# When the weight ring is refilled during the gather of expert rows

## The edit

`give_back` no longer waits for the last gather. SyncE issues the six loads into the ring as soon as TensorE has used the last lent row (row 5 of 512 in layer 0, row 8 of 256 in layer 1, counted from 0). Nothing else differs.

```diff
-    def give_back(self, k, sp, s, last_landed):
+    def give_back(self, k, sp, s):
 
         sp.wait_ge(s.summed, self.count)
-        sp.wait_ge(*last_landed)
         for u in self.units:
             for v in (u, u + 1):
                 load_unit(k, sp, v + RING)
...
         @block.sync
         def _(sp):
-            early.give_back(k, sp, s, landing(N - 1))
+            early.give_back(k, sp, s)
```

## What the kernel has to compute

```python
def peer_ffn(h, wq, subkeys, u, v):
    ...
    eidx = jnp.take_along_axis(cidx, pos, axis=-1)       # 8 heads x 16 experts for each token
    gate = jax.nn.softmax(top, axis=-1).astype(h.dtype)
    ...
    def block(args):
        hk, ek, gk = args                                 # 128 tokens
        act = jax.nn.gelu(jnp.einsum('ted,td->te', u[ek], hk), approximate=False)
        return jnp.einsum('te,ted->td', gk * act, v[ek])
```

## Baseline

| what | before |
|---|---|
| time, median of three runs | 4414.42 us |
| profiled execution / its span | 4411.01 us / 4409.2 us |
| busy: PE, DVE, ACT, POOL | 86%, 64%, 42%, 21% of the span |
| software queue (the gathers) | 805.36 MB, 44.4% of 16 engines' span |
| hardware queue (weights and the rest) | 334.65 MB, 24.4% of 16 engines' span |
| first dot product of an experts stage, last one | layer 0: 523.2 us, 1810.1 us; layer 1: about 2129 us, 2764.9 us |
| moved over 700 to 1100 us, DMA share | 419 GB/s, 1.01 |
| moved over 1500 to 1790 us, DMA share | 415 GB/s, 1.01 |
| moved over 2400 to 2600 us, DMA share | 418 GB/s, 1.01 |
| after layer 1: first ring load issued, first weight cast | 2764.97 us, 2786.03 us |

### One profiled run, no edit

How to read it: one execution, slowest core, us unless ns; L and a number is a source line. 1 busy time by engine, 2 the same in 40 slices (tenths; PEclk the granted TensorE clock), 3 DMA queues, 4 the chain that set the end, 5 groups by cost and what they waited for, 6 DMA issues and landing times. The chain is left out here.

```text
span 4409.2 us, 59825 instructions
## 1 busy us (share of the span) xinstructions
PE 3777.7 (86%) x22067; PEld 2744.3 (62%) x22067; DVE 2801.4 (64%) x5912; ACT 1843.4 (42%) x4240; POOL 926.4 (21%) x862
## 2 busy tenths in 40 slices
PE   7978987777777777798877777899989999999999
PEld 5867732332232322587532222789989998899899
DVE  4465576666666766566776765566566575565665
ACT  5353233333333333455333333555444454445553
POOL 0011144444444444101444443000010002000000
PEclk9999999999999999998999999999999999999999
DMA  5275499999999999532899999425534551355265
GB/s 203 91 267 178 174 419 421 420 420 414 417 412 416 418 412 413 222 115 81 343 421 421 419 415 417 152 86 169 164 108 133 170 158 49 92 172 160 86 173 153
DMA packets 205748, 1143.83 MB, mean 259 GB/s; under 512 B 24064, under 2 KB 25600, under 8 KB 106640
## 3 DMA queue, kind: packets, MB, share of 16 engines
q0 software_dynamic: 110592, 805.36, 44.4%
q1 hardware_dynamic: 94864, 334.65, 24.4%
HBM read 1138.87 MB, written 1.05 MB: 259 GB/s over the span
## 5 line engine op out<-in xcount | busy, mean ns | idle before, releaser
L449 PE MATMUL bank<-x_high,w_high 128*128 128x272 f32 (+3 forms) x3464 | 1060.8, 306 | 11.1 <-DVE w_low L519 7.2
L449 PE MATMUL bank<-x_high,w_low 128*128 128x272 f32 (+3 forms) x3464 | 1046.9, 302 | 0.0
L449 PE MATMUL bank<-x_low,w_high 128*128 128x272 f32 (+3 forms) x3464 | 1044.1, 301 | 0.0
L476 ACT CAST w_high<-ring 128x1024 fp32r<-128x1024 f32 (+2 forms) x541 | 554.6, 1029 | 844.6 <-PE bank L449 809.6
L1686 PE MATMUL bank<-early_rows,diag 128*128 128x512 f32 x1536 | 732.3, 615 | 194.5 <-ACT diag L1745 194.2
L519 DVE TENSOR_TENSOR w_low<-ring,w_high 128x1024 fp32r<-128x1024 f32 (+2 forms) x541 | 647.1, 1198 | 312.3 <-ACT w_high L476 310.5
L449 PEld LDWEIGHTS bank<-x_high,w_high 128*128 128x128 f32 (+1 forms) x3464 | 652.8, 188 | 40.7 <-DVE w_low L519 10.6
L1686 PEld LDWEIGHTS bank<-early_rows,diag 128*128 128x128 f32 x1536 | 286.1, 194 | 624.4 <-ACT diag L1745 319.3
L449 PEld LDWEIGHTS bank<-x_low,w_high 128*128 128x128 f32 (+1 forms) x3464 | 653.6, 189 | 20.5
L449 PEld LDWEIGHTS bank<-x_high,w_low 128*128 128x128 f32 (+1 forms) x3464 | 652.7, 188 | 20.0
L1789 DVE CUSTOM_DVE_ANT_0 junk<-early_rows,hT 128x1024 f32<-128x1024 f32 x384 | 470.2, 1224 | 242.2 <-DMA early_rows<-in_peer_uv,expert 232.1
(11 more groups left out here) (444 smaller groups left out, 4970.2 us busy)
## 6 DMA issues: line engine op xcount, KB each, us to landing
ring<-in_w_gate_up SPq DMA_DIRECT2D x176, 512.0 KB, 3.7
ring<-in_w_mod SPq DMA_DIRECT2D x80, 512.0 KB, 6.6
ring<-in_w_in SPq DMA_DIRECT2D x64, 512.0 KB, 3.7
ring<-in_fox_w_in SPq DMA_DIRECT2D x64, 512.0 KB, 3.7
ring<-in_w_down SPq DMA_DIRECT2D x64, 512.0 KB, 3.5
ring<-in_peer_wq SPq DMA_DIRECT2D x32, 512.0 KB, 3.7
ring<-in_gdn_w_in SPq DMA_DIRECT2D x32, 512.0 KB, 3.7
ring<-in_w_down SPq DMA_DIRECT2D x32, 384.0 KB, 3.7
```

The source lines that it names most:

```text
L449: last = pe.matmul(k.bank[c % outs_banks][0:m, 0:nt], w[:, slot, cols], xx[:, t, t0:t0 + nt], start=(t == 0 and n_pass == 0), stop=(t == c ...
L476: act.copy(k.w_high[:, made % SPLIT, 0:width(made)], k.ring[:, made % RING, 0:width(made)]).then_inc(k.high_made, 1)
```

## Forecast, written ahead of the run

The prediction took the DMA engines to bound the kernel where the change acts: 8.0 and 6.9 us of loads, 14.9 - 3.4 = 11.5 us, 4414.4 + 11.5 = 4426 us. It gave 8 chances in 10 for 4417 to 4431 us.

## Timing with the edit

The edit hardly moved the run time (+0.22%).

The changed kernel took 4425.56 us (median of 21 runs, 4417.13 to 4434.24). The kernel before, timed 21 times beside it, took 4415.96 us (4411.65 to 4422.83). The ratio is 1.0022, with a 95% interval of 1.0016 to 1.0028: about 10 us slower, and clear of chance. Single runs of either kernel differ by more than that, so the length of a stage in the trace says more here than one total.

The account below looks back on a forecast made before the run.

Parts of the forecast that it names:

- No gain at the ends of the stages: Behind both experts stages: earlier ring loads gain nothing, as after layer 0 the first cast has no idle time before it.
- The gross price of the loads, 14.9 us: In both experts stages: 3.15 MB and about 2.69 MB at about 392 GB/s delay later gathers by 8.0 and 6.9 us.
- Less what idle DMA time takes in, 3.4 us: Early in the experts stages, while VectorE still chooses experts: loads fill idle DMA time, taking 3.4 us off the delay.
- The rival, landed rows that cover the delay so that nothing remains: Early in each stage: landed rows cover the delay, loads slip into gaps, only noise remains, 4415 us; within 0.2% chance 0.28.

## Review

### Why the prediction was right

The main cause first. The change lets SyncE load 5.84 MB of weights early in the two experts stages (at row 5 of 512 and row 8 of 256; a row is one gathered expert for each token) instead of behind them. The length of a stage is taken here from its first dot product to ScalarE's table load behind it. Through nearly all of such a stage the 16 DMA engines are full (share 1.01, 415 to 421 GB/s), and the gathers of expert rows set its length. The loads are 3.15 MB in layer 0's stage and 2.69 MB in layer 1's; before, they ran after the last gather, when the engines had nothing else to do. Every later gather is delayed, and the stages grew by 6.2 and 4.4 us, 10.6 us in all, against a measured total of about 10 us. The proof is a kernel that moved nothing and only added loads of the same bytes at the same moment: its stages grew by 5.0 and 4.8 us. With a sixteenth of the bytes the total stayed at a ratio of 1.0003; its stages came out at -0.6 and +2.3 us, and a stage in which nothing at all was changed came out at +1.6 us, so single stage lengths are good to about 2 us.

- **No gain at the ends of the stages.** This held. The forecast took it from the first cast, the step that reads the loaded weights: after layer 0 it had no idle time in front of it. The first 137 us behind layer 0's stage took 137.57 us before and 137.55 us after, and the first cast after layer 1 came 13.94 us after the stage's table load in either. That cast does have 3.64 us of idle time in front of it, which the forecast did not say ("the same"), but TensorE's instruction queue ended it and no load. The wait that was removed was SyncE's alone: before, the loads after layer 0 had landed by 1820 us, and the norm that runs ahead of the dense stage kept the cast until 1826.75 us.
- **The gross price of the loads, 14.9 us** (5.84 MB at 392 GB/s, the rate of such loads without gathers beside them). This held. In a kernel that issues the same loads only when TensorE has used row 63 of each stage, where nothing is idle, the stages grew by 8.0 and 6.8 us, and within the trace the dot products fell back by 8.1 and 6.6 us across the loads. The rate beside the gathers was 416 GB/s, by which it would be 14.0 us; these lengths don't tell the two apart, and that 14.9 us came out to the tenth is chance.
- **Less what idle DMA time takes in, 3.4 us.** This was a guess more than a sum. Two stretches of 5 us gave 1.5 us, or 2.8 us by the rates, "neighbouring stretches may double it", and no row gives 3.4. Against the loads at row 63, the change had 1.8 us less in layer 0 and 2.5 us less in layer 1, 4.3 us. With it the sum would have been 10.6 and not 11.5 us. As these lengths are good to about 2 us, 3.4 and 4.3 us can't be told apart. The bytes of layer 0's first 60 us agree: 0.52 MB more were moved, 1.2 us at 421 GB/s, for the 1.8 us of layer 0.
- **The rival, landed rows that cover the delay so that nothing remains.** It fell. Idle DMA time, while VectorE was still busy choosing experts, took in about 4.3 of 14.9 us. Then VectorE waits for gathers (10.2 us more in all than before), and the delay stays to the end of the stage: in layer 0 the dot products are 6.3 us late at row 28 and 6.1 us at row 511.

That the forecast time, 4426 us, and the measured one, 4425.56 us, lie within half a microsecond is partly luck. The forecast added 11.5 us to a median of three runs, 4414.4 us; 21 runs of the same kernel gave 4415.96 us, and the measured difference is 9.6 us.

The Trainium skill, page "DMA: Bandwidth & Descriptors", section "Issuing engines are not separate DMA queues", says that transfers started by different engines end up on the same 16 DMA engines and interleave there. The traces agree: with SyncE's loads beside GpSimd's gathers the rate was 416 GB/s, no more than the 421 GB/s of the gathers alone.

The Trainium skill, page "DMA: Bandwidth & Descriptors", section "Rules for kernel authors", advises for overlap with compute to issue a DMA early and to wait late. Here that did not pay: issued early, the same loads cost 10.6 us of stage length and bought nothing, because what they overlapped with was DMA work, and issued late they were already hidden behind the norm.

What is open: the kernel with added loads was 4.7 us above the changed one in the medians, with stage lengths equal within their spread and overlapping intervals. The traces put 4.6 us of its profiled span ahead of the first experts stage, but whether that holds for its other runs isn't known.

### What to carry to other kernels

In this kernel a prefetch was free only where the DMA engines were idle, not where the issuing engine was. Before a load is moved ahead, look at two places: the first reader of its data (does it wait at all?) and the DMA share of the stretch that the load would move into. If the share there is 1 and that stretch waits for DMA, expect the price to be the load's bytes at the full rate, and a late load hidden behind a norm is the better place; if it has to be early, the part where a compute engine limits the stage is cheaper (here 10.6 us with the loads in that part, against 14.9 us with the loads in the full stretch that follows it).

### What the runs showed of the hardware that was not expected

A load of 512 KB lands much later beside gathers. For the six loads of `w_in` the median from issue to landing is 5.8 us before, where they are issued behind layer 0's last gather, and 16.8 us after, where they are issued among the gathers. Before and after:

```profile
ring<-in_w_in SPq DMA_DIRECT2D x6, 512.0 KB, 5.8
```

```profile
ring<-in_w_in SPq DMA_DIRECT2D x6, 512.0 KB, 16.8
```

The gathers beside them have medians of 12.7 to 13.1 us. With 16.8 us a load would no longer be in time for a reader that follows closely: after layer 0 the first cast came 16.6 us after the first load's issue in the kernel before.

The scatter of single runs is wider than the effect, 11 us before and 17 us after, and some of what differs between two traces goes with TensorE's granted clock in stretches that the change doesn't touch: 0.87 against 1.00 in the same 20 us of the first attention, with 1642.22 against 1637.11 us for all that follows layer 1's stage; and behind layer 0's last dot product the same nine TensorE instructions took 5.46 us at 0.81 and 3.91 us at 1.00, which moves the length of that stage by 1.6 us.
